# Conditioning sums of a two-block fp32 model: the first one accumulated on TensorE, the later ones in column groups with a turn a chunk later

## What was changed

Sum 0 is no longer accumulated on VectorE. TensorE multiplies each 1 MB piece of `w_ada` with a column of c, broadcast to 32 columns, in four column groups of 32 output partitions each, and accumulates over the eight pieces in two banks; the four relative-bias products are issued ahead of them, and the loads of further pieces wait for TensorE's step. The result is copied out, turned by four transposes and added to the bias. Half of the high split of the second chunk of the first stage is moved behind half of the conditioning of x. Sums 1, 3, 4, 5 and 6 make 4 products of up to 512 columns, one in each column group, in place of 16 (or 8) of 128; ScalarE copies the result out, TensorE turns it with 4 (or 2) transposes, and VectorE adds the bias. In the dense layer the groups stand behind the up product (n = 9 and 18), the turns at n = 10 and 19, and VectorE's part at n = 11 and 20. The wait for the result is moved from the gate product to the up product of the pairs 4 and 7. Sum 2 keeps its form. The core of the diff (the ScalarE queue's order of small loads and the bias copies, moved ahead, is left out):

```diff
--- before.py
+++ after.py
...
         elif slot_of[i] == NRAW + 4:
-            s.wait_ge(*dve_ada("step", 7))
+            s.wait_ge(*pe_ada("front", 7))
...
+    def split_hi_half(a, part):
+        n = cursor["hi"]
+        i, h = halved[n], size(halved[n]) // 2
+        if part == 0:
+            a.wait_ge(*raw[slot_of[i]](i))
+            if n >= NH:
+                a.wait_ge(*used(halved[n - NH]))
+        z = a.activation(HI[:, n % NH, h * part:h * part + h], raw_at(i)[:, h * part:h * part + h], ACT.Copy)
+        if part:
+            z.then_inc(*hi.up(i))
+            cursor["hi"] += 1
+        else:
+            z.then_inc(*act_fm.up("halfhi", i))
...
-            s.wait_ge(*dve_ada("step", prev))
+            s.wait_ge(*(pe_ada("front", prev) if n == 0 else dve_ada("step", prev)))
...
                 if n in SAME_SUM:
-                    v.wait_ge(*pe_ada("sum", SAME_SUM[n]))
+                    v.wait_ge(*pe_ada("turned", SAME_SUM[n]))
...
+    FCOL = ar(2304, 512)
+
+    def pe_front_step(t, m):
+        _, parts, sl, slot, _, _ = ADA[m]
+        t.wait_ge(*ada_in[sl](m))
+        if m == 0:
+            t.wait_ge(*dve_front("c"))
+        for half, bank in ((0, 7), (1, 3)):
+            for j in range(4):
+                z = t.matmul(PS[32 * j:32 * j + 32, bank, 0:256], view(PC[:, m:m + 1], [0, 32]),
+                             slot[:, 512 * j + 256 * half:512 * j + 256 * half + 256], start=(m == 0), stop=(m == 7))
+        z.then_inc(*pe_ada.up("front", m))
+
+    def pe_front_turn(t):
+        t.wait_ge(*act_front("fcol"))
+        t.wait_ge(*dve_front("fcol"))
+        turn(t, [(PS[:, 7, 128 * n:128 * n + 128], FCOL[:, 128 * n:128 * n + 128]) for n in range(4)]).then_inc(
+            *pe_ada.up("fturned"))
+
+    def act_front_columns(a):
+        a.wait_ge(*pe_ada("front", 7))
+        a.activation(FCOL[:, 0:256], PS[:, 7, 0:256], ACT.Copy).then_inc(*act_front.up("fcol"))
+
+    def dve_front_columns(v):
+        v.wait_ge(*pe_ada("front", 7))
+        v.tensor_copy(FCOL[:, 256:512], PS[:, 3, 0:256]).then_inc(*dve_front.up("fcol"))
+
+    def dve_front_sum(v):
+        v.wait_ge(*pe_ada("fturned"))
+        v.tensor_tensor(MOD[:, 0, 0:16].rearrange("p (j n) -> p j n", j=4), view(PS[:, 7, 0:1], [32, 4], [128, 4]),
+                        pcols("b_ada0", 16).rearrange("p (j n) -> p j n", j=4), ALU.add).then_inc(*dve_ada.up())
+        v.wait_ge(*dve_ada.last())
+        v.tensor_scalar(MOD[:, 0, 8:16], MOD[:, 0, 8:16], 1.0, None, ALU.add).then_inc(*dve_ada.up("mod", 0))
+
+    def pe_ada_sum(t, n, bank):
 
         t.wait_ge(*dve_ada("step", ADA_OF[n]))
         for j in range(ADA_SUM[n][2]):
-            z = t.matmul(PS[:, bank, at + j:at + j + 128], SUMMED[n][:, 128 * j:128 * j + 128], ones, start=True, stop=True)
+            z = t.matmul(PS[:, bank, j:j + 128], SUMMED[n][:, 128 * j:128 * j + 128], ones, start=True, stop=True)
         z.then_inc(*pe_ada.up("sum", n))
 
-    def dve_ada_sum(v, n, bank, at=0):
+    def pe_ada_groups(t, n, bank):
+        w = 32 * ADA_SUM[n][2]
+        t.wait_ge(*dve_ada("step", ADA_OF[n]))
+        for j in range(4):
+            z = t.matmul(PS[32 * j:32 * j + 32, bank, 0:w], ones[:, 0:32], SUMMED[n][:, w * j:w * j + w], start=True,
+                         stop=True)
+        z.then_inc(*pe_ada.up("sum", n))
+
+    def act_ada_groups(a, n, bank):
+        w = 32 * ADA_SUM[n][2]
+        a.wait_ge(*pe_ada("sum", n))
+        a.activation(SUMMED[n][:, 0:w], PS[:, bank, 0:w], ACT.Copy).then_inc(*act_res.up("adacols", n))
+
+    def pe_ada_turn(t, n, bank):
+        t.wait_ge(*act_res("adacols", n))
+        turn(t, [(PS[:, bank, 128 * b:128 * b + 128], SUMMED[n][:, 128 * b:128 * b + 128])
+                 for b in range(ADA_SUM[n][2] // 4)]).then_inc(*pe_ada.up("turned", n))
+
+    def dve_ada_sum(v, n, bank):
         l, q0, r = ADA_SUM[n]
-        v.wait_ge(*pe_ada("sum", n))
-        z = v.tensor_tensor(MOD[:, l, q0:q0 + r], PS[:, bank, at:at + r], pcols(f"b_ada{l}", r, q0), ALU.add)
+        if n in (0, 2):
+            v.wait_ge(*pe_ada("sum", n))
+            z = v.tensor_tensor(MOD[:, l, q0:q0 + r], PS[:, bank, 0:r], pcols(f"b_ada{l}", r, q0), ALU.add)
+        else:
+            v.wait_ge(*pe_ada("turned", n))
+            z = v.tensor_tensor(MOD[:, l, q0:q0 + r].rearrange("p (j b) -> p j b", j=4),
+                                view(PS[:, bank, 0:1], [32, 4], [128, r // 4]),
+                                pcols(f"b_ada{l}", r, q0).rearrange("p (j b) -> p j b", j=4), ALU.add)
...
         t.wait_ge(*hot.all())
         for h in range(4):
             if h == 3:
                 t.wait_ge(*act_front("bias", 0))
             t.matmul(PS[:, 4 + h % 3, 0:384], view(relb[0:33, h:h + 1], [0, 128]), HOT[0:33, :], start=True,
                      stop=True).then_inc(*pe_front.up("bias", h))
-        for m, n in ((5, 6), (6, 5)):
-            t.wait_ge(*dve_ada("step", m))
-            for _ in range(n):
-                t.matmul(PS[:, 3, 0:128], ident, ident, start=True, stop=True)
+        pe_front_step(t, 0)
+        t.wait_ge(*par0.all())
+        turn(t, [(PS[:, 0, 0:128], PR[:, 0, :])]).then_inc(*pe_front.up("param", 0))
+        pe_front_step(t, 1)
+        pe_front_step(t, 2)
+        t.wait_ge(*dve_front("posrow"))
+        t.matmul(PS[:, 2, 0:80], ONER, SROW, start=True, stop=True)
+        for k in range(2):
+            z = t.matmul(PS[:, 2, 128 + k:129 + k], POSF[:, 128 * k:128 * k + 128], ONER[:, 0:1], start=True, stop=True)
+        z.then_inc(*pe_front.up("small"))
+        pe_front_step(t, 3)
+        t.wait_ge(*par.all())
+        turn(t, [(PS[:, 1, 0:late_at - 128], PR[0:late_at - 128, 1, :])]).then_inc(*pe_front.up("param", 1))
+        t.wait_ge(*act_front("bias", 1))
+        for m in range(4, 8):
+            pe_front_step(t, m)
+            for _ in range(4 if m < 7 else 0):
+                t.matmul(PS[:, 5, 0:128], ident, ident, start=True, stop=True)
+        pe_front_turn(t)
         t.wait_ge(*one_in.all())
-        pe_ada_sum(t, 0, 7)
...
+        act_front_columns(a)
         split_hi(a)
-        split_hi(a)
+        split_hi_half(a, 0)
...
-        for m in range(8):
-            ada_step(v, m)
-            if m == 2:
-                v.wait_ge(*small.all())
-                v.tensor_copy(POSF, POSI).then_inc(*dve_front.up("posrow"))
-        split_lo(v)
+        v.wait_ge(*small.all())
+        v.tensor_copy(POSF, POSI).then_inc(*dve_front.up("posrow"))
+        dve_front_columns(v)
+        split_lo(v)
+        v.wait_ge(*act_front("param", 0))
+        dve_front_sum(v)
         split_lo_half(v, 0)
-        v.wait_ge(*act_front("param", 0))
-        dve_ada_sum(v, 0, 7)
...
-        ret_scores(2, 3)
         if l == 0:
             t.wait_ge(*dve_mix("lg", l, 1))
-            pe_ada_sum(t, 1, 3)
+            pe_ada_groups(t, 1, 3)
+        ret_scores(2, 3)
         turn_probs(0)
+        if l == 0:
+            pe_ada_turn(t, 1, 3)
         turn_probs(1)
         rows(2, 1)
...
         decay(0)
+        if l == 0:
+            act_ada_groups(a, 1, 3)
         split_hi(a)
         probs(0)
...
     def pe_ffn1(t):
         def done(n, p):
-            if n in (9, 18, 30):
-                t.wait_ge(*act_ffn("ffn", "silu", p - 1))
-                pe_ada_sum(t, 2 + n // 9, 2 * ((p + 1) % 2))
+            if n in (9, 18):
+                t.wait_ge(*dve_ffn("ffn", "hid", p - 1))
+                pe_ada_groups(t, 2 + n // 9, 2 * ((p + 1) % 2) + 1)
+            if n in (10, 19):
+                pe_ada_turn(t, 2 + n // 9, 2 * ((p + 1) % 2) + 1)
+            if n == 29:
+                t.wait_ge(*dve_ffn("ffn", "hid", p - 1))
+                pe_ada_groups(t, 5, 2)
+                pe_ada_groups(t, 6, 3)
             if n == 30:
-                pe_ada_sum(t, 6, 2 * ((p + 1) % 2), 16)
+                pe_ada_turn(t, 6, 3)
+                pe_ada_turn(t, 5, 2)
...
-        pe_ffn(t, "ffn", ("f", 0), lambda p: act_ffn("ffn", "silu", p) if p not in (2, 5) else dve_ada("mod", 3 + p // 3),
-               lambda p: dve_ffn("ffn", "hid", p), done, before_end, True)
+        pe_ffn(t, "ffn", ("f", 0), lambda p: act_ffn("ffn", "silu", p),
+               lambda p: dve_ffn("ffn", "hid", p) if p not in (2, 5) else dve_ada("mod", 3 + p // 3), done, before_end, True)
...
             act_hidden(a, "ffn", p, HF[:, p % 2, :])
+            if p in (3, 6):
+                act_ada_groups(a, 2 + p // 3, 2 * ((p + 1) % 2) + 1)
+            if p == 10:
+                act_ada_groups(a, 6, 3)
+                act_ada_groups(a, 5, 2)
...
             split_lo(v)
-            if n in (9, 18):
-                dve_ada_sum(v, 2 + n // 9, 2 * ((p + 1) % 2))
+            if n in (11, 20):
+                dve_ada_sum(v, 2 + n // 9, 2 * (p % 2) + 1)
             if n < 28:
                 ada_step(v, ADA1 + n)
...
```

(29 more changed lines are left out.)

## The program it belongs to

```python
mod = c @ w_ada[layer] + b_ada[layer]          # (1, 1024) @ (1024, 6144), for each layer
sh_a, sc_a, g_a, sh_f, sc_f, g_f = [m[:, None, :] for m in jnp.split(mod, 6, -1)]
h = x * (1.0 + sc_a) + sh_a
u = h @ w_in[layer]
...
x = _layer_norm(DEEPNORM_ALPHA * x + (1.0 + g_a) * mix, ln_g[layer, 0], ln_b[layer, 0])
h = x * (1.0 + sc_f) + sh_f
f = _swiglu(h, ffn_w_gate[i], ffn_w_up[i], ffn_w_down[i])
x = _layer_norm(DEEPNORM_ALPHA * x + (1.0 + g_f) * f, ln_g[layer, 1], ln_b[layer, 1])
```

## Baseline

| | us |
|---|---|
| median of three runs | 2598.14 |
| the profiled execution, its own time | 2595.11 |
| span of its profile | 2593.3 |
| TensorE matmuls busy | 2543.2 (98%) |
| VectorE busy | 2158.1 (83%) |
| ScalarE busy | 1524.7 (59%) |
| share of TensorE in the chain that ended last | 84% |

### Its profile

One profiled execution on the slowest core, in us unless ns is written; L12 is line 12 of the kernel. 1 busy time (PEld: TensorE's weight loads), 2 busy tenths in 40 slices (PEclk: granted clock), 3 DMA queues, 4 the chain that ended last, 5 costly groups with the idle time before them and its releaser, 6 DMA issues.

```text
span 2593.3 us, 37210 instructions
## 1 busy us (share of the span) xinstructions
PE 2543.2 (98%) x15367; PEld 2264.9 (87%) x15367; DVE 2158.1 (83%) x2430; ACT 1524.7 (59%) x1580; POOL 74.1 (3%) x111
## 2 busy tenths in 40 slices
PE   7999999999999999999999999999999999999998
PEld 6889989878888888888888899999999999998998
DVE  6988878799889989888989989975577799854877
ACT  3533345667777777777777666544554566444544
POOL 1010000100000000000001000000000000000000
PEclk9999999999999999999999999999999999999999
DMA  9669966399999999999999954443655543554553
GB/s 332 228 241 368 363 236 207 106 368 394 394 392 393 384 385 387 382 382 379 368 365 390 337 188 150 158 171 123 211 185 190 183 132 124 176 182 143 179 190 111
DMA packets 380223, 685.62 MB, mean 264 GB/s; under 512 B 27722, under 2 KB 200528, under 8 KB 375120
## 3 DMA queue, kind: packets, MB, share of 16 engines
q1 hardware_dynamic: 358624, 662.02, 71.1%
q10 hardware_dynamic: 19135, 10.14, 1.3%
q0 software_dynamic: 2288, 11.01, 1.1%
HBM read 672.63 MB, written 14.16 MB: 265 GB/s over the span
## 4 chain that ended last, share of the span: by engine, by line
PE 84%; DVE 11%; DMA 2%; ACT 1%; issue 1%; POOL 0%; SPq 0%; POOLq 0%; DVEq 0%; ACTq 0%
PE PS L467 25%; PE PS L469 24%; PE PS L468 24%; DVE AR L3150 3%; PE PS L575 3%; DVE LO L462 2%; PE PS L2830 2%; PE PS L1762 2%; DMA RAW<-in_w_ada_dram 1%; DMA AR<-in_w_ada_dram 1%; PE PS L785 1%; ACT HI L441 1%; DMA RAW<-in_w_in_dram 1%; PE PS L2894 1%; PE PS L2873 1%
## 5 line engine op out<-in xcount | busy, mean ns | idle before, releaser
L462 DVE TENSOR_TENSOR LO<-RAW,HI 128x2048 fp32r<-128x2048 f32 (+1 forms) x407 | 921.9, 2272 | 150.4 <-ACT HI L441 149.4
L441 ACT ACTIVATE HI<-RAW 128x2048 fp32r<-128x2048 f32 x410 | 780.6, 1905 | 332.1 <-PE PS L469 288.4
L467 PE MATMUL PS<-X1H,HI 128*128 128x256 f32 (+1 forms) x2128 | 607.7, 286 | 5.8 <-DVE X1L L659 4.7
L468 PE MATMUL PS<-X1L,HI 128*128 128x256 f32 (+1 forms) x2128 | 603.3, 284 | 0.0
L469 PE MATMUL PS<-X1H,LO 128*128 128x256 f32 (+1 forms) x2128 | 603.2, 283 | 0.0
L467 PE MATMUL PS<-HI,X1H 128*128 128x512 f32 x1056 | 418.4, 396 | 4.0 <-DVE LO L462 3.6
L467 PEld LDWEIGHTS PS<-X1H,HI 128*128 128x128 f32 (+1 forms) x2128 | 407.6, 192 | 11.4 <-issue 6.5
L469 PE MATMUL PS<-HI,X1L 128*128 128x512 f32 x1056 | 412.1, 390 | 0.0
L468 PE MATMUL PS<-LO,X1H 128*128 128x512 f32 x1056 | 411.4, 390 | 0.0
L468 PEld LDWEIGHTS PS<-X1L,HI 128*128 128x128 f32 (+1 forms) x2128 | 407.7, 192 | 1.6
L469 PEld LDWEIGHTS PS<-X1H,LO 128*128 128x128 f32 (+1 forms) x2128 | 407.7, 192 | 0.5
(11 more groups left out here) (434 smaller groups left out, 2689.9 us busy)
## 6 DMA issues: line engine op xcount, KB each, us to landing
RAW<-in_w_in_dram SPq DMA_DIRECT2D x66, 1024.0 KB, 5.4
RAW<-in_expert_w_gate_dram SPq DMA_DIRECT2D x66, 1024.0 KB, 7.8
RAW<-in_expert_w_up_dram SPq DMA_DIRECT2D x65, 1024.0 KB, 8.4
RAW<-in_expert_w_down_dram SPq DMA_DIRECT2D x61, 1024.0 KB, 7.7
RAW<-in_ffn_w_up_dram SPq DMA_DIRECT2D x55, 1024.0 KB, 5.7
AR<-in_expert_w_down_dram SPq DMA_DIRECT2D x51, 1024.0 KB, 8.2
AR<-in_expert_w_up_dram SPq DMA_DIRECT2D x47, 1024.0 KB, 8.0
AR<-in_expert_w_gate_dram SPq DMA_DIRECT2D x46, 1024.0 KB, 7.8
```

The costliest lines, as they stand in the source:

```text
L441: a.activation(HI[:, n % NH, 0:size(i)], raw_at(i), ACT.Copy).then_inc(*hi.up(i))
L462: v.tensor_tensor(LO[:, m % NH, 0:n], raw_at(i), HI[:, m % NH, 0:n].bitcast(F32), ALU.subtract).then_inc(*lo.up(i))
L467: t.matmul(o, lh, rh, start=first, stop=False)
L468: t.matmul(o, lh, rl, start=False, stop=False)
```

## Expected

TensorE was taken to bound the dense layer of block 0, the loads of w_ada and the stream what comes before. Terms -1.5 - 1 + 12.4 - 2.4 = +7.5 us gave 2605.5 us, range 2597 to 2614.

## On the chip

New time over old: 1.0083, so slower.

The kernel after takes 2619.94 us (median of four runs, 2617.91 to 2621.24), against 2598.3 us before: a ratio of 1.0083, 95% interval 1.0066 to 1.0101. It is slower by 21.6 us.

What follows compares the result with a forecast made beforehand.

Steps and rivals of the forecast that it cites:

- The front and the mixer would give 2.5 us: Ahead of the dense layer: 1.5 us off the front by accumulating sum 0 on TensorE, 1 us off the mixer for sum 1.
- TensorE waits 3.2 us for each turn: Dense layer, sums 3 and 4: the turn waits behind ScalarE's high split (1.91), hidden copy (0.61) and groups' copy (about 0.6).
- TensorE waits 4.8 us for each up product: Dense layer, n = 11: the up product waits for VectorE's bias behind high split 1.92, low split 2.29, then 0.4.
- The waits cost their own length and no more: Dense layer: only the lengths of the waits, 3.2 and 4.8 us, were counted; no lower clock was priced.
- net 6.2 us longer, twice: Dense layer, sums 3 and 4: waits of 3.2 and 4.8 us against 1.8 us saved for each sum; 12.4 in all.
- The groups run side by side, 1.0 us each: Dense layer, sums 3 and 4: four groups cost about one 512-column product, 1.0 us; with turns 1.0, in place of 3.74.
- Sums 5 and 6 give 2.4 us: Sums 5 and 6 go from 5.52 us to about 3.1, with a chunk between groups and turns: 2.4 us less.
- the slower side: Whole kernel: slower by over 0.2%, given a chance of 0.65.

## Review

### Why the direction was right and the size wrong

The main cause of the 21.6 us is where the new sums are read, not how they are made. Two hand-overs inside the dense layer stand behind work that TensorE itself has just released, so TensorE waits for them, 15.6 us in all, and runs at half its clock for a while afterwards. Moving two statements out of that place, the copy of the groups' result on ScalarE and the adding of the bias on VectorE, took 19.5 us off. The rest is the order of the front: with the bias products behind again 6.8 us went. With both undone the kernel took 2594.69 us; the kernel before, measured beside it, took 2597.34.

- **The front and the mixer would give 2.5 us** (1.5 and 1). This step failed, with the wrong sign for the front: the first product started at 41.48 us instead of 34.38. The prediction did say that the bias products go first, at 1.3 us each, and that the pieces of `w_ada` are "released no sooner". It then counted a gain all the same, and never set the start of step 0: the bias products waited until 10.47 us for a small load, step 0 ran at 15.9, and the fifth piece was requested at 17.88 us instead of 7.86. The DMA queue, full in the kernel before, ran short (289 GB/s over the first 32 us, before 366). Put back behind, the same accumulation started its first product at 35.36 us. With the whole front as in the kernel before, 7.5 us went (the intervals of both runs reach some 4 us to each side); with the 1.5 us that were not gained this step is about 9 us of the 14.4 by which the forecast of 2605.5 us fell short. The 1 us for the mixer is of a fair size: with the old front and the new sum 1 the mixer's end came 1.9 us earlier, though between profiles of the same instructions that mark moved by 4 us (173.98 to 178.13 in four), so this is not sharp.
- **TensorE waits 3.2 us for each turn.** Right: 3.06 us, twice (the prediction's own terms add up to 3.1). The chain is high split 1.91, hidden copy 0.61, copy of the groups 0.58; the end of the down chunk releases the first, and the other two stand behind it.
- **TensorE waits 4.8 us for each up product.** Right: 9.5 us in two, though the terms of the prediction add up to 4.6. With the bias moved ahead of the low split alone the kernel took 2604.48 us, 15.5 less, so this is the larger of the two waits.
- **The waits cost their own length and no more.** This is the step that was left out, in "net 6.2 us longer, twice". After the waits the granted clock stood at 0.50 (1.2 GHz) in the stretches from 248 to 254 us and from 262 to 268, where TensorE had been idle just before (245.5 to 248.6 us and 257.5 to 262.3); at 250 us a 256-column product started every 0.21 us, five microseconds later every 0.12. Filling the waits with products that nobody reads, and leaving the waits in, brought the clock to 1.00 in the same stretches and the kernel to 2613.68 us: 6.3 us less with more work. In the profile, from the groups of sum 3 to the variance behind the dense layer, it was 9.0 us less. The Trainium skill, "TensorE: Matmul & The Clock Gate", Part 1, says that the gate follows how busy the engine has been; these traces agree, with 0.50 behind a wait and 1.00 behind a filled one. Not every wait was followed by it: with the bias moved alone, one of the two waits ahead of the turns left the clock at 1.00, and only 3.4 us of TensorE's work ran at the lower level instead of 20.7. Half of that difference, 8.7 us, comes on top of the 9.5 us of the wait itself; the profile is 17.6 us shorter in this part, so moving the wait gave more than its length.
- **The groups run side by side, 1.0 us each.** Right: four of 512 columns took 1.06 us in place of 3.74 for the sixteen. The Trainium skill, "TensorEngine Tiling (Array Packing)", Key Properties, says that different tiles can load weights and multiply in parallel. The traces agree: the four have as many columns in all as the sixteen had, so one after another they would take 3.74 us by the same pace, and they ran 3.5 times faster.
- **Sums 5 and 6 give 2.4 us.** Their own time fell from 5.52 us to 1.50 + 0.82 = 2.32, where 3.1 was forecast. There no wait is new, as copy and turn have a whole down chunk between them and ScalarE's copies do not stand behind a split.

The sum of this part of the dense layer, from the traces: 15.6 us of waits and 10.3 for the clock, less 7.2 that the shorter sums save, makes 18.7; from the groups of sum 3 to the variance behind the layer the kernel after took 162.58 us and the kernel before 144.00, which is 18.6. The clock's share moves from one execution to the next: in two other profiles with the same dense layer it was 10.5 and 6.1 us.

So two terms were wrong, the front by about 9 us and the clock, put at nothing, by about 10. That is more than 14.4 us together. The sums saved about 1 us more than forecast, and the profiled execution of the kernel before was 3.2 us below its median, so these shares are good to a few microseconds only. Starting from 2598.14 us the forecast's own sum of +7.5 gives 2605.6, not 2605.5, which changes nothing.

The forecast of the slower side held, the range (2597 to 2614) did not: it was drawn around a sum in which the front had the wrong sign, and had no room for a clock that falls.

### What to carry to other kernels

Shorter work on a full engine saves its length only if its result comes back in time. A result that TensorE needs again soon is copied and read by other engines, each of which works through its queue in the order written. Look at what stands in front of the copy and of the last reader there: if it is a split that waits for TensorE's newest chunk, put the copy and the reader ahead of it. When TensorE takes over a buffer's release, everything ahead of it in its queue delays the loads; set the start of the first step before counting a gain. And price each new wait on TensorE at its length and, beside it, at half of the microseconds of lower clock that may follow, 3.4 to 5.8 of them after each wait in the kernel after.

### What the runs showed of the hardware

- In this dense layer, where TensorE was otherwise full, waits of 4.8 us (six, in three profiles) were all followed by a granted clock of 0.50. Of eight waits of 3.06 us six were, and two left the clock at 1.00. In the kernels with the waits moved, one of 2.47 us and one of 2.07 were followed by 0.50, and two of 1.46 and 1.45 were not. The length of a wait alone does not tell the two cases apart here. Each time TensorE worked 3.2 to 6.0 us at the lower clock.
- A step of eight 32-column fp32 products of 256 columns took 1.07 us late in the front and 1.93 us for the first one behind the bias products, 0.13 and 0.24 us a product. In the kernel with the bias products behind, the step at 21.19 us took 1.93 us at a granted clock of 0.50. The first steps of both kernels (at 15.89 and at 6.65 us) took 1.93 us too, but the profile has a granted clock of 1.00 there: pace and column do not agree at the start of the trace.
- In that same kernel the granted clock fell near 17 us, after 8 us (8 to 16) of which TensorE had been busy for 5.25, and stood at 0.50 until 27 us, though TensorE was busy without a gap from 17 us on:

```profile
20.00:28.00 8.00, 8.00 (x50) 4.08 (x49) 0.00 (x0) 0.98 (x2) 0.00 (x0) 0.56 1.06 362
```

What kept the clock down in a queue that full stays open; it was not tried.

- A load of 49.5 KB, requested at 3.38 us among the 1 MB pieces, was there only at 10.47 us.
